# Norms as lanes beside the projections, unscaled halves for the feed-forward, and four changed stages in a three-block layer

## The edit

The function rms_norm goes. Its parts become lanes of the phase that finishes the tiles: Norm squares and sums each tile behind the projection that writes it and leaves the inverse root, spread over 128 partitions, in a buffer `scale`. Ahead of the two mixers another lane, Scaled, multiplies and cuts the tiles tile by tile beside the first projection. Ahead of the two feed-forwards nothing is scaled: Norm cuts x times gain, and feed_forward multiplies its products by `scale` on VectorE. The norm behind the first block's last projection is a Norm too; Residual adds its result to x, and the next Norm runs on it. The down projection is a lane (Down).

```diff
+def spliced(slots, marks):
+    order, done = [], 0
+    for mark in marks:
+        order += [0] * (min(mark, slots) - done) + [1]
+        done = min(mark, slots)
+    return order + [0] * (slots - done)
+class Norm(Lane):
...
+    def sp(self, sp):
+        if self.free is not None:
+            self.free(sp)
+        sp.dma_start(self.to_rows[:, :], self.A["rows_of_tiles"][0:4, 0:4 * P]).then_inc(self.loaded, 16)
+        yield
+    def act(self, act):
+        for t in range(KT):
+            self.ready(act, t)
+            if t >= 2:
+                act.wait_ge(self.summed, t - 1)
+            act.activation(self.sq[:, t % 2, :], self.source(t), ACT.Square).then_inc(self.squared, 1)
+            if self.cut is not None:
+                gain, halves = self.cut
+                act.activation(halves.hi[:, t, 0:self.T], self.source(t), ACT.Copy, scale=gain(t)).then_inc(self.hi_done, 1)
+            yield
+        yield
+        act.wait_ge(self.mean_done, 1)
+        act.activation(self.root[:, 1], self.root[:, 0], ACT.Sqrt).then_inc(self.root_done, 1)
+        yield
+    def rest(self, eng, t):
+        gain, halves = self.cut
+        eng.wait_ge(self.hi_done, t + 1)
+        return eng.scalar_tensor_tensor(halves.lo[:, t, 0:self.T], self.source(t), gain(t), halves.hi[:, t, 0:self.T].bitcast(F32),
+                                        ALU.mult, ALU.subtract)
+    def pe(self, pe):
+        G, quarter = self.k.select.shape[1] // 2, self.quarter
+        yield
+        for t in range(KT):
+            pe.wait_ge(self.squared, t + 1)
+            for j in range(4):
+                last = pe.matmul(self.sums[0:4, 0:quarter], self.k.select[:, G - j:G - j + 4], self.sq[:, t % 2, j * quarter:(j + 1) * quarter],
+                                 start=t == 0 and j == 0, stop=t == KT - 1 and j == 3)
+            last.then_inc(self.summed, 1)
+            yield
+        pe.wait_ge(self.loaded, 16)
+        pe.wait_ge(self.inverted, 1)
+        for j in range(4):
+            at = j * quarter % self.w
+            last = pe.matmul(self.wide[:, j * quarter // self.w, at:at + quarter], self.to_rows[:, j * P:(j + 1) * P], self.root[:, 0],
+                             start=True, stop=True)
+        last.then_inc(self.spread, 1)
+        yield
+    def dve(self, dve):
+        for t in range(KT):
+            if self.cut is not None:
+                self.rest(dve, t).then_inc(self.lo_even if t % 2 == 0 else self.lo_odd, 1)
+            yield
+        yield
+        dve.wait_ge(self.summed, KT)
+        dve.tensor_scalar(self.root[:, 0], self.sums[0:4, 0:self.quarter], 1.0 / D, EPS, ALU.mult, ALU.add).then_inc(self.mean_done, 1)
+        dve.wait_ge(self.root_done, 1)
+        dve.reciprocal(self.root[:, 0], self.root[:, 1]).then_inc(self.inverted, 1)
+        dve.wait_ge(self.spread, 1)
+        dve.tensor_copy(self.scale.rearrange("p (n w) -> p n w", n=self.n), self.wide[:, :, 0:self.w]).then_inc(self.done, 1)
+        yield
...
+class Scaled(Lane):
...
+    def ready(self, eng, t):
+        eng.wait_ge(self.lo_even if t % 2 == 0 else self.lo_odd, t // 2 + 1)
+    def rest(self, eng, t):
+        eng.wait_ge(self.hi_done, t + 1)
+        return eng.tensor_tensor(self.halves.lo[:, t, 0:self.T], self.full[:, t % 4, :], self.halves.hi[:, t, 0:self.T].bitcast(F32), ALU.subtract)
+    def act(self, act):
+        for t in range(KT):
+            act.wait_ge(self.scaled, t + 1)
+            act.activation(self.halves.hi[:, t, 0:self.T], self.full[:, t % 4, :], ACT.Copy).then_inc(self.hi_done, 1)
+            yield
+        yield
+    def dve(self, dve):
+        for t in range(KT + 1):
+            if t < KT:
+                if t >= 4:
+                    self.ready(dve, t - 4)
+                dve.scalar_tensor_tensor(self.full[:, t % 4, :], self.source(t), self.gain(t), self.scale, ALU.mult, ALU.mult).then_inc(self.scaled, 1)
+            if t >= 2 and t % 2 == 0:
+                self.rest(dve, t - 1).then_inc(self.lo_odd, 1)
+            yield
...
+class Residual(Lane):
...
+    def add(self, eng, t):
+        eng.wait_ge(self.scaled, t + 1)
+        return eng.tensor_tensor(self.out(t), self.out(t), self.source(t), ALU.add)
+    def dve(self, dve):
+        self.scale_ready(dve)
+        for t in range(KT):
+            dve.scalar_tensor_tensor(self.source(t), self.source(t), self.gain(t), self.scale, ALU.mult, ALU.mult).then_inc(self.scaled, 1)
+            if t % 2 == 0:
+                self.add(dve, t).then_inc(self.even, 1)
+            yield
...
+    def pe(self, pe):
+        for i, c, at in self.chunks():
+            slot = self.ws.ready(pe, self.first, at)
+            if c == 0 and i >= 2:
+                pe.wait_ge(self.added, i - 1)
+            for piece in range(self.n):
+                cols = slice(piece * self.w, (piece + 1) * self.w)
+                for j in range(c * KT, min((c + 1) * KT, FFT)):
+                    block = slice(j % KT * P, (j % KT + 1) * P)
+                    x_hi, x_lo = self.source(j)
+                    last = three_products(pe, self.acc[:, i % 2, piece, 0:self.w], (self.ws.hi[:, slot, block], self.ws.lo[:, slot, block]),
+                                          (x_hi[:, cols], x_lo[:, cols]), j == 0, j == FFT - 1)
+            last.then_inc(self.ws.used, 1)
+            yield
+        yield
+    def dve(self, dve):
+        def add(i):
+            dve.wait_ge(self.ws.used, self.first + (i + 1) * self.per)
+            out = self.out(i).rearrange("p (n w) -> p n w", n=self.n)
+            dve.tensor_tensor(out, out, self.acc[:, i % 2, :, 0:self.w], ALU.add).then_inc(self.added, 1)
+        for i, c, at in self.chunks():
+            if c == 0 and i >= 1:
+                add(i - 1)
+            yield
+        add(KT - 1)
+        yield
 def tiles_of(buffer, n, w, offset=0):
...
                         for c in range(2 * u, 2 * u + 2):
                             ws.round(act, *at.args(c + AHEAD))
-                        act.wait_ge(ws.used, first + 2 * (i + 1))
-                        act.activation(gate_pad[:, u, 2:2 + T].rearrange("p (n w) -> p n w", n=n), acc[:, u, 0, :, 0:w],
-                                       ACT.Copy).then_inc(gate_copied, 1)
                         act.wait_ge(conv_done, i + 1)
                         act.activation(conv[:, u, :], conv[:, u, :], ACT.Silu).then_inc(silu_done, 1)
                 rounds(act, steps, U, finish)
@@ -1188,25 +1313,34 @@
                 def finish(r, count, start):
                     for u in range(count):
                         i = r * U + u
-                        chain = Chain(dve, dve_link, 1 + i * 3)
+                        chain = Chain(dve, dve_link, 1 + i * 5)
                         taps = [k.vec[:, bass.ds(conv_w + FFT * tap + i, 1)] for tap in range(3)]
-                        dve.wait_ge(gate_copied, i + 1)
+                        dve.wait_ge(ws.used, first + 2 * i + 1)
+                        chain.link(dve.tensor_tensor(gate_pad[:, u, 2:2 + T].rearrange("p (n w) -> p n w", n=n), acc[:, u, 0, :, 0:w], factor, ALU.mult))
                         chain.link(dve.tensor_scalar(conv[:, u, :], gate_pad[:, u, 0:T], taps[0],
                                                      k.vec[:, bass.ds(conv_b + i, 1)], ALU.mult, ALU.add))
                         chain.link(dve.scalar_tensor_tensor(conv[:, u, :], gate_pad[:, u, 1:1 + T], taps[1], conv[:, u, :], ALU.mult, ALU.add))
                         dve.scalar_tensor_tensor(conv[:, u, :], gate_pad[:, u, 2:2 + T], taps[2], conv[:, u, :],
                                                  ALU.mult, ALU.add).then_inc(conv_done, 1)
+                        dve.wait_ge(ws.used, first + 2 * (i + 1))
+                        if not start:
+                            dve.wait_ge(rest_done, (r - 1) * U + u + 1)
+                        chain.link(dve.tensor_tensor(full[:, u], acc[:, u, 1, :, 0:w], factor, ALU.mult))
                         dve.wait_ge(silu_done, i + 1)
-                        if not start:
-                            dve.wait_ge(rest_done, (r - 1) * U + u + 1)
-                        chain.link(dve.tensor_tensor(full[:, u], conv[:, u, :].rearrange("p (n w) -> p n w", n=n), acc[:, u, 1, :, 0:w], ALU.mult))
+                        chain.link(dve.tensor_tensor(full[:, u], conv[:, u, :].rearrange("p (n w) -> p n w", n=n), full[:, u], ALU.mult))
                         dve.tensor_copy(tile_at(hidden.hi, i, n, w), full[:, u]).then_inc(step_done, 1)
                 rounds(dve, steps, U, finish)
-        project(nc, ws, KT, [(lambda t: hidden.tile(t, T), FFT, P)], n, w, None,
-                lambda dve, chain, i, acc, tmp: dve.tensor_tensor(tile_at(x, i, n, w, off), tile_at(x, i, n, w, off), acc(0), ALU.add),
-                unroll=4)
+        with phase(nc) as (sem, sbuf, psum):
+            down = Down(sem, psum, ws, lambda t: hidden.tile(t, T), n, w, x)
+            if next_norm is None:
```

(167 more changed lines are left out.)

521 lines of the change are left out of this document (251 added, 270 removed).

## The program it belongs to

```python
def hybrid_layer(x, c, ...):                          # first block
    shift, scl, gate = jnp.split(jax.nn.silu(c) @ w_ada + b_ada, 3, axis=-1)
    h = rmsnorm(x, g_pre) * (1.0 + scl[:, None]) + shift[:, None]
    ys = (short_conv_mixer(h, ...), nsa_mixer(h, ...), gmlp_mixer(h, ...))
    ...                                               # merged = sum of sigmoid(h @ w) * (ys[i] @ w_br[i])
    return x + gate[:, None] * rmsnorm(merged @ w_out, g_post)

def _rmsnorm(a, gain):
    return a * lax.rsqrt(jnp.mean(a * a, axis=-1, keepdims=True) + EPS) * gain

def _conv_ffn(u, w_up, conv_w, conv_b, w_down):       # D_FF = 2816, three taps
    z = u @ w_up
    gate, val = z[..., :D_FF], z[..., D_FF:]
    gp = jnp.pad(gate, ((0, 0), (CONV_WIDTH - 1, 0), (0, 0)))
    conv = conv_b + sum(gp[:, i:i + tp] * conv_w[i] for i in range(CONV_WIDTH))
    return (jax.nn.silu(conv) * val) @ w_down

# second and third block
h = h + mixer(_rmsnorm(h, attn_norm), ...)
h = h + _conv_ffn(_rmsnorm(h, ffn_norm), ...)
```

## The kernel as it stood

| what | value |
|---|---|
| time, median of 3 runs (lowest to highest) | 3330.89 us (3327.81 to 3335.61) |
| profiled execution: its time, its span | 3334.52 us, 3332.8 us |
| TensorE (PE) busy | 3032.6 us, 91% of the span |
| weight loads (PEld) busy | 2486.4 us, 75% |
| VectorE (DVE) busy | 1123.0 us, 34% |
| ScalarE (ACT) busy | 1152.6 us, 35% |
| GpSimd (POOL) busy | 1240.2 us, 37% |
| mean granted clock of TensorE | 0.943 of full speed |

### Profiler output for the unedited kernel

How to read it: one execution, slowest core, us unless ns; L and a number is a source line. 1 busy time by engine, 2 the same in 40 slices (tenths; PEclk the granted TensorE clock), 3 DMA queues, 4 the chain that set the end, 5 groups by cost and what they waited for, 6 DMA issues and landing times. The chain is left out here.

```text
span 3332.8 us, 44710 instructions
## 1 busy us (share of the span) xinstructions
PE 3032.6 (91%) x17513; PEld 2486.4 (75%) x17513; DVE 1123.0 (34%) x2511; ACT 1152.6 (35%) x2136; POOL 1240.2 (37%) x599
## 2 busy tenths in 40 slices
PE   4879999998999959999999989999897899989998
PEld 3765557887877757766787989999786756868877
DVE  4116651111132031664353432220364732322210
ACT  3237763222243223343354422221233345423221
POOL 3232214454344412122122535544354422535543
PEclk8889999999999977999899989999898999989999
DMA  6320002232232202012122412223222222413322
GB/s 225 109 63 20 20 15 87 89 101 82 89 108 83 89 26 69 26 45 64 64 78 81 160 58 88 88 88 97 69 79 91 73 69 78 163 63 95 101 88 95
DMA packets 83502, 272.96 MB, mean 82 GB/s; under 512 B 9879, under 2 KB 10135, under 8 KB 83204
## 3 DMA queue, kind: packets, MB, share of 16 engines
q1 hardware_dynamic: 80956, 267.62, 25.3%
q10 hardware_dynamic: 2376, 3.00, 0.3%
HBM read 255.68 MB, written 14.90 MB: 81 GB/s over the span
## 5 line engine op out<-in xcount | busy, mean ns | idle before, releaser
L157 POOL TENSOR_TENSOR weights_lo<-weights_raw,weights_hi 128x1024 fp32r<-128x1024 f32 x415 | 1009.1, 2438 | 1370.5 <-ACT weights_hi L149 1370.3
L149 ACT ACTIVATE weights_hi<-weights_raw 128x1024 fp32r<-128x1024 f32 x415 | 436.8, 1056 | 859.0 <-PE acc L721 347.5
L195 PE MATMUL acc<-h_hi,weights_hi 128*128 128x264 f32 (+1 forms) x1616 | 546.9, 338 | 44.2 <-PEq L87 36.2
L719 PE MATMUL acc<-h_hi,weights_hi 128*128 128x512 f32 (+1 forms) x1336 | 509.1, 381 | 50.4 <-PEq L513 18.9
L196 PE MATMUL acc<-h_lo,weights_hi 128*128 128x264 f32 (+1 forms) x1616 | 545.3, 337 | 0.0
L197 PE MATMUL acc<-h_hi,weights_lo 128*128 128x264 f32 (+1 forms) x1616 | 545.1, 337 | 0.0
L720 PE MATMUL acc<-h_lo,weights_hi 128*128 128x512 f32 (+1 forms) x1336 | 477.6, 358 | 0.0
L721 PE MATMUL acc<-h_hi,weights_lo 128*128 128x512 f32 (+1 forms) x1336 | 476.8, 357 | 0.0
L719 PEld LDWEIGHTS acc<-h_hi,weights_hi 128*128 128x128 f32 x1336 | 262.6, 197 | 139.8 <-issue 108.8
L195 PEld LDWEIGHTS acc<-h_hi,weights_hi 128*128 128x128 f32 x1616 | 307.9, 191 | 76.9 <-issue 46.3
L196 PEld LDWEIGHTS acc<-h_lo,weights_hi 128*128 128x128 f32 x1616 | 308.1, 191 | 30.8
(11 more groups left out here) (392 smaller groups left out, 4815.4 us busy)
## 6 DMA issues: line engine op xcount, KB each, us to landing
weights_raw<-in_stream SPq DMA_DIRECT2D x415, 512.0 KB, 3.6
weight_ring<-in_w_ada SPq DMA_DIRECT2D x24, 512.0 KB, 12.2
gates<-gate_tiles SPq DMA_DIRECT2D x24, 264.0 KB, 4.4
gate<-gates SPq DMA_DIRECT2D x8, 792.0 KB, 5.8
gates<-gate_tiles SPq DMA_DIRECT2D x24, 256.0 KB, 4.3
gate<-gates SPq DMA_DIRECT2D x8, 768.0 KB, 5.6
flipped<-bias_rows SPq DMA_DIRECT2D x8, 320.0 KB, 4.6
x<-in_x ACTq DMA_DIRECT2D x1, 2048.0 KB, 21.5
```

What stands on the lines that cost most here:

```text
L149: act.activation(self.hi[:, at % CUT, :], self.raw[:, at % RAW, :], ACT.Copy).then_inc(self.hi_done, 1)
L157: pool.tensor_tensor(self.lo[:, at % CUT, :], self.raw[:, at % RAW, :], self.hi[:, at % CUT, :].bitcast(F32), ALU.subtract).then_inc(self. ...
L195: pe.matmul(accs[half], w_hi, x_hi[:, cols], start=start, stop=False)
L719: pe.matmul(out, left[0], right[0], start=start, stop=False)
```

## A guess before measuring

TensorE was taken as the bound, busy 3032.6 of 3332.8 us, its idle time mostly at stage borders. Norms 20 + compress 22 + other borders 15 + opening 8 = 65 us off 3331 gave 3266 us, range 3225 to 3305.

## On the chip

Run time went down by 2.8%.

The changed kernel takes 3241.65 us (median of 4 runs, 3235.86 to 3243.37), the kernel before 3333.25 us (median of 4, 3327.81 to 3340.63): 0.9724 of its time, 95% interval 0.9705 to 0.9743. About 92 us went, and the time lies inside the stated range; the sum behind the forecast named 65 us.

What follows compares the result with a forecast made beforehand.

Steps and rivals of the forecast that it cites:

- compress: Compress stage: loses its 10.4 us wait for weights and two borders of 5.8 us, 22 us in all.
- the opening: Kernel start: scales first in the stream and x in halves cut most of a 12.1 us wait; 8 us gained.
- norms: Two feed-forward norms about 6 us each, the pair between the first blocks 6, ahead of the third 2; together 20 us.
- borders of the same stages: Merged start of the second attention, first block's last projection and two down projections: about 15 us gained.
- The tail of a norm: Behind a norm's last tile: 5 us for square, mean, root and spread, then a 3 us phase border.
- The norm ahead of the third block: Before the third block: about 2 us gained, since scaling is still paced tile by tile.
- The 10.4 us wait for its weights: In compress: this wait was to go, as part of the 22 us there.
- The two borders beside compress: Older-kind borders at compress, put at 5.8 us each, both to go as part of the 22 us.
- The slower rival: ScalarE and VectorE queues delay 40 norm tile slots about 2 us each: 80 us lost, 3346 us; chance slower 0.06.
- VectorE's extra products in the feed-forward: Feed-forward: VectorE takes over the 0.605 us gate copy and one more product, staying in TensorE's shadow.

## Review

### Why the forecast held, and which of its terms did not

The forecast was 3266 us with a range of 3225 to 3305; 3241.65 was measured. The direction and its main reason were right: most of what the change removes is idle time of TensorE, 72 of about 92 us, and some 56 of these lie in the stretches, from the first block's end on, that hold a norm, its scaling, a feed-forward or the third block's convolution. The terms were sized less well, and three were missing. That the time fell into the range was in part luck: compress and the opening gave 15 us less than their terms, while the index products' stage, the stage behind it and the paced convolution, for which the sum had nothing, gave 30 us in these two traces (17.9 + 6.6 + 6.0).

**The main cause: the norms and their borders, about 45 us.** Added over the stretches (first block's end 12.3, second's start 0.6, its end 11.4, feed-forwards and down projections with the third block's first norm 2.7 + 7.6 + 4.8, the third's end 7.7, less 1.9 for its slower start), this is half of the gain, where the forecast had 20 for norms and about 15 for borders of the same stages. The tail of a norm was mis-sized: it was put at 5 us plus a border of 3. These are the rows of the second block's feed-forward norm (start, length, [idle before]), in the kernel before and in the changed one:

```profile
1934.13 7.36 PE L447 MATMUL acc<-sq,const 128*4 128x132 f32 x64 [1.94 <-ACT sq L418]
1943.30 1.77 PE L454 MATMUL wide<-scale,to_rows 4*128 4x132 f32 x8 [1.81 <-DVE scale L467]
1955.56 0.56 PE L195 MATMUL acc<-h_hi,weights_hi 128*128 128x264 f32 x1 [10.49 <-PEq L87]
```

```profile
1889.76 1.13 PE L1041 MATMUL acc<-gate 4*128 4x132 f32 x8 [2.28 <-DVE gate L1055]
1892.51 0.56 PE L195 MATMUL acc<-h_hi,weights_hi 128*128 128x264 f32 x1 [1.61 <-PEq L406]
```

Two waits of 2.28 and 1.61 us are left where the kernel before idled about 14.2 us (1.94 + 1.81 + 10.49). What gives it is not that a norm runs beside its projection: with both feed-forward norms put behind theirs the stretches took 112.4 and 111.3 us against 112.7 and 113.1. It is the scaling pass that no longer stands between norm and feed-forward: with both feed-forwards given scaled halves again, in a stage of their own, the kernel took 3267.35 us, 25.7 more, and TensorE idled 15.33 us at that place instead of 1.61. That is more than these two stretches had gained (11.4 + 7.7); the added stage also has a border of its own. No run put the other norms back; for them the cause is read off the waits alone. At the first block's end TensorE idles 14.6 us where it idled 29.0. The norm ahead of the third block, put at 2 us because scaling stays paced tile by tile, leaves waits of 1.78 and 4.99 us where they were 2.16, 1.78 and 10.28.

**Missing: the index products, 9 to 29 us.** The sum had no term for them. They stand in TensorE's in-order program, with projections behind them. With the pairs alone put into the kernel before, it took 3302.22 us instead of 3331.21; with single products put back into the changed kernel, it took 3250.74 instead of 3241.65. Three things make it up. A change of TensorE between a product on 32 rows and a projection is paid half as often: two single products of 384 columns hold TensorE for 2 x 1.58 = 3.16 us, a pair of them on the same rows for 2.86. Two products on different groups of rows run side by side: 1.58 us for a pair of 384 columns, 1.58 for a single one, 2.86 for a pair on the same rows. The Trainium skill, page TensorEngine Tiling (Array Packing), section Key Properties, says that different tiles of the array can run their weight loads and products in parallel; the trace agrees with these three numbers. And the clock differs.

Taking TensorE's busy time in the stage times its granted clock as its work, an estimate from the rows, single products make 207 and 208 us (240.34 x 0.86 and 236.24 x 0.88), pairs on the same rows 202 (226.91 x 0.89, one trace), pairs as in the change 189 to 191 in five traces: about 6 us from fewer changes and 12 from running side by side. Waiting takes 4 to 8 of these 12 back: TensorE idles 8.9 to 12.8 us in the stage with pairs as in the change and 4.7 with pairs on the same rows. So in total time a pair on the same rows took as little as one on neighbouring rows (3241.81 us); the side-by-side part is seen in the products and not in the end. The rest of what the stage shows is clock. At its start, behind a border wait of 1.2 to 1.4 us, the granted clock stood at 0.50, the lower of TensorE's two levels (1.2 and 2.4 GHz), for 51.2 and 47.8 us with single products, 44.4 with pairs on the same rows and 20.5 to 41.0 with pairs as in the change.

**The clock was not in the sum.** The head-norm stage, which the change touches only in the ring of stored gates, took 93.6 us before and 87.0 after. Before, the granted clock was 0.55 from 1594.0 to 1609.2 us, close to the lower level, behind 1.25 us of waiting; after, it stayed at 1.00 behind 1.22 us of the same wait. With the pairs alone in the kernel before, this stage fell to 85.7 us at 0.99; in the changed kernel it took 87.0 at 0.98 with single products and 93.5 at 0.89 with pairs on the same rows. So these 7 us follow none of the edits, and which edit's timing will tip the clock can't be read ahead.

**Compress was over-sized: 22 us forecast, 8.8 in its stretch and 2.9 in the next.** The 10.4 us wait for its weights was to vanish and measured 10.5. The load stands in SyncE's program at the slot of the lane, behind eight loads of the weight stream: it was issued at 142.1 us, and TensorE had reached the lane at 141.5. The wait only moved. The two borders beside compress were put at 5.8 us each, the mean of six; in the kernel before they measured 1.20 and 3.57. So TensorE idles only 2.7 us less in this stretch; the other 6.1 us are busy time, at a granted clock of 0.92 where it was 0.83, as the windows before and after show (start:end, length, busy us of TensorE, its loads, VectorE, ScalarE, GpSimd, granted clock, DMA share, GB/s):

```profile
122.60:229.50 106.90, 86.46 (x523) 80.90 (x523) 7.95 (x14) 23.15 (x37) 23.75 (x10) 0.83 0.21 70
```

```profile
119.10:217.20 98.10, 80.36 (x522) 75.00 (x522) 8.10 (x15) 22.58 (x37) 28.33 (x14) 0.92 0.24 80
```

In the first attention behind it, TensorE's wait of 6.49 us for GpSimd's first distance table is gone, as that table is now built beside compress. The stage took 256.1 to 256.3 us in five traces of kernels with the same program there; the changed kernel's own trace has 260.5, at a granted clock of 0.96 for 0.98, so the gain there is 2.9 us in this trace and about 7 in the others.

**The opening was over-sized: 8 us forecast, 3.5 measured.** TensorE starts 15.1 us earlier (39.3 for 54.4), but the first projection is paced by the tiles: until 62 us the granted clock was 0.50, its lower level of 1.2 GHz, and TensorE waited 3.4 us between the tiles for GpSimd's rests; 11.6 us of the lead were given back. In the kernel before the granted clock of the first 11.6 us was 0.78.

**The convolution's pace, 7.4 us, was not in the sum.** Without it VectorE runs 18 steps of the convolution in one row of 12 us, two of GpSimd's weight rests beside it take 13.7 us instead of 8.5, the next chunk of weights comes late, and TensorE waits 7.0 us instead of 1.7. With the pace removed the stretch took 153.6 us instead of 146.2, while the total (3242.68 us) stayed within its spread, so the 7.4 us are shown in the stretch and not in the end.

**The slower rival didn't come.** Queues held back by the 40 tile slots were to cost 80 us. TensorE's waits for squares of the new norms add up to about 7 us, most of them in the residual between the first two blocks; its loads wait 10.3 us for weight rests where they waited 34.7; and VectorE's extra products in the feed-forward stayed in the shadow, as forecast: the stage got 2.7 and 3.9 us shorter.

What stays open: why the clock falls in one trace and not in another of the same program; the stage with the pairs took 217.6 to 230.8 us in traces in which its program did not differ. How much of the gain at the first block's end and in the down projections is the norm's and how much the border's, no run separates.

### What to carry to other kernels

Count idle time of the bound engine at the borders first, each border by itself (those beside compress measured 1.2 and 3.6 us where the mean said 5.8), then ask for each norm which pass stands between the sum and the first product; leaving a pass out (scaling afterwards, on the product) gave more than putting it beside something. Short products on few rows that are strewn among full ones cost a change each: batch them. Neighbours on different groups of rows shorten the batch further, which here didn't reach the end. A load is issued at its place in the queue's program, so a lane that needs it early must have that place early.

### What was not expected

VectorE and GpSimd slow each other. GpSimd's weight rest has a median of 2.4 us and took up to 11.4 us in the kernel before, beside the row of convolution steps. In the feed-forward it is the other way round, as the rows of the tile gate_pad show (least, median, most ns):

```profile
L1319 DVE TENSOR_TENSOR gate_pad<-acc,scale x44: 691/700/709, 1901.4 to 3100.5; 128x528 f32<-128x528 f32 x22, 128x512 f32<-128x512 f32 x22
L1320 DVE TENSOR_SCALAR conv<-gate_pad,vec x44: 545/551/556, 1902.2 to 3101.4; 128x528 f32<-128x528 f32 x22, 128x512 f32<-128x512 f32 x22
L1322 DVE SCALAR_TENSOR_TENSOR conv<-gate_pad,vec,conv x44: 2639/2662/2836, 1902.8 to 3102.1; 128x528 f32<-128x528 f32 x22, 128x512 f32<-128x512 f32 x22
L1323 DVE SCALAR_TENSOR_TENSOR conv<-gate_pad,vec,conv x44: 750/760/770, 1905.6 to 3104.8; 128x528 f32<-128x528 f32 x22, 128x512 f32<-128x512 f32 x22
```

The gate, multiplied on VectorE, takes 0.70 us instead of ScalarE's 0.605, but the second tap takes 2.66 us where the same operation right behind it takes 0.76; all 44 start while GpSimd makes a rest (in one step the rest runs from 1914.25 to 1916.64 us, the tap from 1914.38 to 1917.20). The Trainium skill, page SBUF — State Buffer, section Who interferes with whom, says that VectorE and GpSimd share one pair of ports, held exclusively. These rows agree with it, and so does the kernel before: there none of the 44 second taps overlaps any work of GpSimd, and they take 0.75 to 0.77 us:

```profile
L1196 DVE SCALAR_TENSOR_TENSOR conv<-gate_pad,vec,conv x44: 750/760/770, 1971.1 to 3195.6; 128x528 f32<-128x528 f32 x22, 128x512 f32<-128x512 f32 x22
```

Of the 161 us that VectorE's busy time grew, 44 x 1.9 = 84 are this wait. TensorE doesn't pay for it: the up projections of the two feed-forwards got 2.7 and 3.9 us shorter.
